# One of six weight splits of each expert block on GpSimd in place of VectorE

**Trace summary.** How to read it: one execution, slowest core, us unless ns; L and a number is a source line. 1 busy time by engine, 2 the same in 40 slices (tenths; PEclk the granted TensorE clock), 3 DMA queues, 4 the chain that set the end, 5 groups by cost and what they waited for, 6 DMA issues and landing times. The chain is left out here.

```text
span 2919.8 us, 31394 instructions
## 1 busy us (share of the span) xinstructions
PE 2669.5 (91%) x11890; PEld 2072.3 (71%) x11890; DVE 1879.7 (64%) x2550; ACT 1538.8 (53%) x1705; POOL 180.9 (6%) x158
## 2 busy tenths in 40 slices
PE   6999979993999999988989998698957999999998
PEld 5888868882888888876855443354846888888877
DVE  4112233536888988966443888764447899898964
ACT  4212120222788788765233555454316878878764
POOL 0000000001011111110000000100001111111100
PEclk9999999995999999998989999799978999999999
DMA  3222253215999999975011000001137999999851
GB/s 142 105 80 105 79 202 101 87 58 220 372 385 384 382 381 384 372 297 210 21 41 58 1 29 0 10 1 45 55 132 288 384 377 379 385 386 389 331 219 51
DMA packets 129828, 578.86 MB, mean 198 GB/s; under 512 B 29072, under 2 KB 33296, under 8 KB 75024
## 3 DMA queue, kind: packets, MB, share of 16 engines
q1 hardware_dynamic: 108080, 534.88, 48.1%
q0 software_dynamic: 19296, 33.60, 3.1%
q10 hardware_dynamic: 2304, 8.39, 0.7%
HBM read 549.52 MB, written 63.96 MB: 210 GB/s over the span
## 5 line engine op out<-in xcount | busy, mean ns | idle before, releaser
L1435 DVE TENSOR_TENSOR exp_w_lo<-experts_raw,exp_w_hi 128x2048 fp32r<-128x2048 f32 x400 | 909.3, 2289 | 148.8 <-ACT exp_w_hi L1432 140.1
L1432 ACT CAST exp_w_hi<-experts_raw 128x2048 fp32r<-128x2048 f32 x400 | 763.5, 1913 | 183.1 <-PE exp_ph L355 88.5
L353 PE MATMUL exp_ph<-exp_w_hi,exp_xT_hi 128*128 128x512 f32 x1200 | 477.2, 398 | 5.7 <-DVE exp_xT_lo L1423 5.5
L355 PE MATMUL exp_ph<-exp_w_hi,exp_xT_lo 128*128 128x512 f32 x1200 | 470.7, 392 | 0.0
L354 PE MATMUL exp_ph<-exp_w_lo,exp_xT_hi 128*128 128x512 f32 x1200 | 469.4, 391 | 0.0
L353 PE MATMUL exp_py<-exp_w_hi,exp_small 128*128 128x512 f32 x672 | 273.8, 407 | 16.2 <-DVE exp_small L1429 8.3
L355 PE MATMUL exp_py<-exp_w_hi,exp_small 128*128 128x512 f32 x672 | 266.4, 396 | 0.0
L354 PE MATMUL exp_py<-exp_w_lo,exp_small 128*128 128x512 f32 x672 | 265.9, 396 | 0.0
L353 PEld LDWEIGHTS exp_ph<-exp_w_hi,exp_xT_hi 128*128 128x128 f32 x1200 | 227.5, 190 | 52.6 <-DVE exp_xT_lo L1423 6.7
L355 PEld LDWEIGHTS exp_ph<-exp_w_hi,exp_xT_lo 128*128 128x128 f32 x1200 | 226.5, 189 | 49.0
L354 PEld LDWEIGHTS exp_ph<-exp_w_lo,exp_xT_hi 128*128 128x128 f32 x1200 | 227.0, 189 | 45.7
(11 more groups left out here) (342 smaller groups left out, 3910.0 us busy)
## 6 DMA issues: line engine op xcount, KB each, us to landing
experts_raw<-in_moe_w SPq DMA_DIRECT2D x400, 1024.0 KB, 7.8
gm_in_chunks<-in_a_w_in SPq DMA_DIRECT2D x8, 2048.0 KB, 8.6
gmlp_rows<-gin_act_out SPq DMA_DIRECT2D x64, 256.0 KB, 2.0
gout_v<-gmlp_rows SPq DMA_DIRECT2D x16, 512.0 KB, 5.0
gout_u<-gmlp_rows SPq DMA_DIRECT2D x16, 512.0 KB, 4.0
gout_raw<-in_a_w_out SPq DMA_DIRECT2D x16, 512.0 KB, 8.2
experts_raw<-in_ple_w_gate SPq DMA_DIRECT2D x8, 1024.0 KB, 7.0
at_in_chunks<-in_b_w_in SPq DMA_DIRECT2D x4, 2048.0 KB, 9.6
```

Of the source, the lines that this page charges most:

```text
L353: nc.tensor.matmul(out, x[0], w[0], start=first, stop=False)
L355: return nc.tensor.matmul(out, x[1], w[0], start=False, stop=last)
L1432: return nc.scalar.copy(w_hi[:, slot], raw[:, source])
L1435: return nc.vector.tensor_tensor(w_lo[:, slot], raw[:, source], w_hi[:, slot].bitcast(F32), ALU.subtract)
```

**Timings so far.**

- time, median of three: 2916.83 us
- profiled execution, time / span: 2921.6 / 2919.8 us
- TensorE matmul busy: 2669.5 us, 91%
- VectorE busy: 1879.7 us, 64%
- ScalarE busy: 1538.8 us, 53%
- GpSimd busy: 180.9 us, 6%
- `w_lo` subtractions on VectorE: 400, 909.3 us, mean 2289 ns
- `w_hi` copies on ScalarE: 400, 763.5 us, mean 1913 ns
- loads of expert pieces: 400 of 1024 KB, median 7.8 us from issue to landing

**Task.**

```python
def hier_moe(h, ...):                      # 1024 tokens, D_MODEL 1024, 32 experts, top 2 of a group
    ...
    def expert_block(args):
        xb, e = args                       # up to 128 tokens of one expert
        return (jax.nn.silu(xb @ w1[e]) * (xb @ w3[e])) @ w2[e]      # w1, w3: 1024x512, w2: 512x1024
    buf_y = lax.map(expert_block, (buf_x, block_expert)).reshape(R, D)
    y = buf_y[dest] * g_sorted[:, None].astype(buf_y.dtype)
    return jax.ops.segment_sum(y, tok_sorted, num_segments=T).reshape(B, S, D)
```

**Patch.** The sixth piece (q = 5, the second half of w2) of each of the 32 fixed blocks has its `w_lo` computed by GpSimd with the same subtraction. GpSimd does it after the gather of block b+2 and the scatter of block b-1, in its own order. VectorE skips these pieces. A new semaphore `pool_lo_set` counts GpSimd's splits, and the counts of `w_lo_set` that others wait for are lowered to match. The further blocks are still split by VectorE alone.

```diff
+VECTOR_USES = N_USES - NE
+
+def vector_splits(s):
+    return sum(q != PIECES - 1 for _, q in USES[:s])
...
             def _(sp):
                 for s in range(RAW, N_USES):
-                    sp.wait_ge(w_lo_set, s - RAW + 1)
+                    e, q = USES[s - RAW]
+                    if q == PIECES - 1:
+                        sp.wait_ge(pool_lo_set, e + 1)
+                    else:
+                        sp.wait_ge(w_lo_set, vector_splits(s - RAW + 1))
                     weights.load(sp, s)
...
             def _(pool):
...
+                def split(b):
+                    s = place(b, 5)
+                    pool.wait_ge(w_hi_set, s + 1)
+                    nc.gpsimd.tensor_tensor(w_lo[:, s % SPLIT], raw[:, s % RAW], w_hi[:, s % SPLIT].bitcast(F32), ALU.subtract).then_inc(pool_lo_set, 1)
...
                     gather(b)
                     if b >= 3:
                         scatter(b - 3)
+                    if b >= 2:
+                        split(b - 2)
+                split(NE - 1)
                 for b in (NE - 2, NE - 1):
                     scatter(b)
...
                 def use(b, q):
                     s = place(b, q)
-                    pe.wait_ge(w_lo_set, s + 1)
+                    if q == PIECES - 1:
+                        pe.wait_ge(pool_lo_set, b + 1)
+                    else:
+                        pe.wait_ge(w_lo_set, vector_splits(s + 1))
                     (products13 if q < 4 else products2)(q, s % SPLIT).then_inc(w_used, 1)
...
             def _(dve):
                 def split(s):
-                    if s >= N_USES + AHEAD:
+                    if s >= N_USES + AHEAD or s < N_USES and USES[s][1] == PIECES - 1:
                         return
                     dve.wait_ge(w_hi_set, s + 1)
                     take_w_lo(s % RAW, s % SPLIT).then_inc(w_lo_set, 1)
```

More of the change, by code:

```diff
@@ L1090, in __init__, with given @@
         self.f_squares, self.f_meant, self.f_inv_ready, self.f_rstd_ready, self.xn_ready = (sem(n) for n in ("f_squares", "f_meant", "f_inv_ready", "f_rstd_ready", "xn_ready"))
-    def given(self, w_lo_set, x_turned, xT_lo_set, y_out, y_ready):
+    def given(self, pool_lo_set, w_lo_set, x_turned, xT_lo_set, y_out, y_ready):
+        self.exp_pool_lo_set = pool_lo_set
         self.exp_w_lo_set, self.exp_x_turned, self.exp_xT_lo_set, self.exp_y_out, self.exp_y_ready = w_lo_set, x_turned, xT_lo_set, y_out, y_ready
@@ L1105, in load_ahead @@
         sp.dma_start(self.gcol[:], self.gain.rearrange("o (p k) -> p (o k)", p=P)).then_inc(self.gcol_in, 16)
-        sp.wait_ge(self.exp_w_lo_set, N_USES)
+        sp.wait_ge(self.exp_w_lo_set, VECTOR_USES)
+        sp.wait_ge(self.exp_pool_lo_set, NE)
         sp.dma_start(self.pn, self.p_l.rearrange("(t p) d -> p t d", p=P)).then_inc(self.p_in, 16)
@@ L1110, in freed @@
         def freed(slot):
-            splits_left = {RAW_OF[q]: (q - PIECES if q >= AHEAD else q) for q in range(PIECES)}[slot]
-            sp.wait_ge(self.exp_w_lo_set, count * PIECES + (N_USES + 1 + splits_left))
+            splits_left = {RAW_OF[q]: (q - PIECES + 1 if q >= AHEAD else q) for q in range(PIECES)}[slot]
+            sp.wait_ge(self.exp_w_lo_set, count * PIECES + (VECTOR_USES + 1 + splits_left))
         freed(self.RAW_P)
@@ L1384, in stage_experts @@
         gT_hi_set, gT_lo_set, w_hi_set, w_lo_set, w_used, y_ready = (sem(n) for n in ("gT_hi_set", "gT_lo_set", "w_hi_set", "w_lo_set", "w_used", "y_ready"))
-        x_at_set, y_at_set = sem("x_at_set"), sem("y_at_set")
+        x_at_set, y_at_set, pool_lo_set = sem("x_at_set"), sem("y_at_set"), sem("pool_lo_set")
         x_in, y_out = ([sem(f"{n}{u}") for u in range(2)] for n in ("x_in", "y_out"))
@@ L1447, in stage_experts @@
         tail = PleTail(core, name, sb, sem, inputs, final, y_d, raw, w_hi, w_lo, xg, yo, (xT_hi, xT_lo), small, silu_out, px, ph, py)
-        tail.given(w_lo_set, x_turned, xT_lo_set, y_out, y_ready)
+        tail.given(pool_lo_set, w_lo_set, x_turned, xT_lo_set, y_out, y_ready)
         with nc.Block() as block:
@@ L1453, in _ @@
                 for s in range(RAW, N_USES):
-                    sp.wait_ge(w_lo_set, s - RAW + 1)
+                    e, q = USES[s - RAW]
[3 more added lines that the diff above has]
+                        sp.wait_ge(w_lo_set, vector_splits(s - RAW + 1))
                     weights.load(sp, s)
                 def more_load(j, e, q):
-                    sp.wait_ge(w_lo_set, j * PIECES + (N_USES + q - PIECES + 1))
+                    sp.wait_ge(w_lo_set, j * PIECES + (VECTOR_USES + min(q - PIECES + 2, 0)))
                     weights.load_further(sp, e, q)
@@ L1564, in more_step @@
                     for q in range(4):
-                        pe.wait_ge(w_lo_set, j * PIECES + (N_USES + q + 1))
+                        pe.wait_ge(w_lo_set, j * PIECES + (VECTOR_USES + q + 1))
                         products13(q, SPLIT_OF[q]).then_inc(w_used, 1)
```

**After the run.** New time over old: 1.0079, so slower.

| | before | after |
|---|---|---|
| time, median | 2917.0 us (4 runs) | 2942.0 us (2939.61 to 2944.93, 4 runs) |
| ratio, 95% interval | | 1.0079 [1.0067, 1.0092] |
| profiled execution, span | 2919.8 us | 2943.1 us |
| one steady block | 17.77 us | 18.07 us |

A forecast was written before the change was run, and what follows sets the result against it. TensorE was taken to set the pace in the expert stages, busy for all of a 100 us stretch. The change adding 0 to 2 us to 2917 gave a forecast of 2918 us, range 2913 to 2968.

The forecast's parts named there:

- its rival: Expert stages: GpSimd's reads and VectorE's two-input splits exclude each other, likelier half 2965 us; slower by over 0.2%: chance 0.43.
- the prediction's own sum: Whole kernel: nothing of the change reaches TensorE, so 2917 plus 0 to 2 us, forecast as 2918 us.
- no change: Whole kernel: time within 0.2% of the kernel before, chance 0.50.
- TensorE never waited for the split taken away: Expert stages: the VectorE split removed, 2.29 us a block, was never something TensorE waited for.
- The sixth piece has about 9.9 us for 5.3 to 8: Steady block: piece's rounded half ready at 1003.1, TensorE wants it near 1013; GpSimd's subtraction needs 5.3 to 8 us.
- the estimate: GpSimd's 128x2048 subtraction: 2.5 ns an element from smaller one-input operations, about 5.3 us, perhaps 8 with the second input.
- The raw buffer's later release does no harm: Raw buffer: free 3 to 5.5 us later; its next load has some 15 us with a landing time of 7.8.
- Nothing of this reaches TensorE, 2917 us: Expert stages: neither the moved subtraction nor the later buffer release delays TensorE; 2917 plus 0 to 2 us.
- The evidence brought against that delay: Earlier profile: VectorE's two-input operations ran partly under GpSimd's, which grew evenly with size, unstretched, over overlaps below 1 us.
- The strongest way to slower: Steady block: VectorE's 13.9 us plus 4.5 to 5.3 of blocking against 17.77, so 40 to 90 us more.
- The slack: Steady block: the turned-token remainder ends at 997.02 and TensorE starts on it at 998.06, 1.04 us later.

**Why the prediction missed the direction, and what its rival had right.**

**The main cause.** GpSimd's subtraction (two inputs from SBUF, the on-chip memory, 4.62 us) and VectorE's `w_lo` subtractions (two inputs from SBUF, 2.29 us) hardly run at the same time: whichever starts second waits for nearly the whole overlap (1.39 of 1.53 us, 3.0 of 3.15, 1.21 of 1.34). Once a block VectorE starts one 1.53 us before GpSimd has ended, and it takes 3.68 us in place of 2.29. The remainder of the turned tokens (`exp_xT_lo`, with which TensorE starts the next block) is VectorE's fourth operation after it, and then comes 1.29 us later in the block (18.02 in place of 16.73 us after TensorE's start of the block). Only 1.04 us of slack were there, so TensorE waits 0.24 us, and the block lasts 18.07 us in place of 17.77. With the two engines' work unchanged, but the turned tokens' remainder moved one step earlier on VectorE, the hold-up stayed (6.11 us for a pair of subtractions that takes 4.58 undisturbed) and the block fell back to 17.78 us, the time from 2942.0 to 2924.5 us. With GpSimd filling the piece with zeros for 4.27 us and reading nothing (the piece's low part is left out of the products), no VectorE subtraction was stretched, and the kernel took 2917.5 us. With GpSimd subtracting only half of the columns (the other half left out), so that it ended before VectorE's next subtraction began, the kernel took 2917.4 us.

**Where the 25 us are.** In the profiles the span grew by 23.3 us. Measured between VectorE's last operation of the first and of the last block of a stage, the first expert stage grew by 10.2 us (612.16 to 622.39) and the second by 9.9 us (553.64 to 563.53). Of the first stage's 10.2 us, 29 steady blocks at 0.30 us are 8.6 us; its first block costs 1.0 us more and its last fixed block 1.9 us more, where GpSimd's last two subtractions and VectorE's collide both ways; the further blocks give 1.25 us back. The other 3.2 us of the span lie outside these marks; 2.6 of them ahead of the first stage's first mark, which comes before GpSimd's first subtraction. That mark lies at 731.7 us before and at 734.4 after, and between 731.1 and 734.0 in the four other kernels, so these 2.6 us are most likely a difference between executions; that was not tried by itself.

**What was luck.** The measured 2942 us lies about midway between the prediction's own sum (2918) and that of its rival (2965). The range of 2913 to 2968 holds it because it was drawn wide enough for the rival; neither sum gave it, and what was given the best chance, no change, did not come.

**Point by point.**

- "TensorE never waited for the split taken away": right. It is busy for all of the 100 us before, and VectorE's freed time bought nothing.
- "The sixth piece has about 9.9 us for 5.3 to 8": right that it isn't late, and the price was too high. TensorE's waits for `w_lo` pieces were the same before and after (7.9 us in 2). The operation takes 4.62 us; the estimate went by one-input operations at 2.5 ns an element, and those are the slower kind here: a one-input operation of the full size took 5.57 us.
- "The raw buffer's later release does no harm": right. With the later release kept and GpSimd only writing, the time was that of before (2917.5 against 2918.6 us).
- "Nothing of this reaches TensorE, 2917 us": this step failed. It put the delay between the two engines at nothing and counted each engine's own time. The runs showed a hold-up of 1.39 us a block on VectorE, which used up the slack of 1.04 us and made the block 0.30 us longer.
- The evidence brought against that delay misled: GpSimd's operations in the other stage, whose durations grow evenly with size while VectorE's two-input ones ran partly beside them, read one input. With such an operation in place of the subtraction, 2.49 us of overlap held VectorE up for 0.62 us, and the kernel took 2922.7 us; with the two-input one, 1.53 us of overlap cost 1.39. Evidence from another form of the operation was taken for evidence on this one.
- "The strongest way to slower: the reads exclude each other, 18.4 to 19.2 us a block, 40 to 90 us": the mechanism was right and the size too large. The sum put all of VectorE's work and the whole GpSimd operation in a row. VectorE still stood idle for 3.05 us a block, all of it while GpSimd subtracted, and only the last 1.5 us of GpSimd's 4.62 met a VectorE subtraction. The slack was read well, and the right sum was: hold-up less slack, 1.29 - 1.04 = 0.25 us a block, near the 0.30 us measured; 0.30 us is some 17 us over the 58 steady blocks of both stages (the prediction counted 62), and the stages' first and last blocks add to it.

The Trainium skill, "SBUF — State Buffer", section "Who interferes with whom", states that a VectorE instruction with two SBUF inputs contends with a GpSimd instruction that reads SBUF, not with one that only writes it. The runs agree for the two-input subtraction (1.39 us held up of 1.53) and for the fills (0 of 1.15). For a one-input GpSimd operation the measurement differs from the full block that the page has: 0.62 of 2.49 us.

The Trainium skill, "GPSIMD Engine Reference", section "3.1 Elementwise — side-by-side cycle accounting", gives 4497 ns for a two-input fp32 operation of 2048 elements on GpSimd. The trace's undisturbed 4.62 us agrees within 3%, and this was the nearer price than the rows that the estimate used.

**What to carry to other kernels.**

In this kernel a two-input subtraction moved to GpSimd was free only while VectorE ran no two-input subtraction of its own beside it. Before such a move, look at what VectorE starts while the moved operation runs, and set the hold-up against the slack of the nearest thing that the busiest engine waits for. Where the hold-up can't be avoided, the order on the engine held up can hide most of it: moving one short VectorE operation ahead of a subtraction brought the loss from 25 us down to 6 here. Work moved off an engine that the pacing engine never waits for gained nothing here in any form: the best of these kernels took 2917.4 us, the kernel before 2918.6 (ratio 0.9995 [0.9985, 1.0005]).

**What the runs showed of the hardware.**

- For two-input subtractions from SBUF the engine that starts second waits: VectorE 1.39 us of a 1.53 us overlap and 3.0 of 3.15; GpSimd 1.21 of 1.34. GpSimd's fills held VectorE up for 0 of 1.15 us, its one-input operation for 0.62 of 2.49 and 1.23 of 3.11.
- A one-input GpSimd operation on 128x2048 f32 took longer than the two-input one (5.57 against 4.62 us). At 128x1024 the two-input one took 2.60 us.
- GpSimd's issue of the indirect DMAs grew with the change, from 1124 to 2815 ns a gather and from 1166 to 2132 ns a scatter. With half of the columns the means were 1115 and 1153 ns, with fills 1886 and 1165, with the one-input operation 1259 and 1431. With the turned tokens' remainder one step earlier they stayed long (2819 and 2395 ns) while the block was back at 17.78 us. The cause was not looked for.
